# Moving the cumulative-forget columns of phase A from ScalarE to GpSimd

## The chip, the cores and the metric

The kernel runs on one core of a Trainium2 chip. The metric is the device time of one launch in microseconds. Three timed executions of the kernel before gave 3679.14, 3681.48 and 3682.51 us; the median is 3681.48 us. Engines are named PE (TensorE), ACT (ScalarE), DVE (VectorE), POOL (GpSimd) and SP (SyncE, which here only issues DMAs).

## What is computed

One step of a one-layer streaming encoder, on 1024 prompt frames and 64 sample frames. The part that matters here is the forgetting attention: each key carries, beside its 64 values, a 65th one, the negated running sum of the log forget values.

```python
logf = log_sigmoid(f_logit + b_f)
c_all = cumsum(concat([logf_past, logf]), axis=1)          # per head
s = einsum('bqhd,bkhd->bhqk', q_blk, k_all)
s = s + cq[..., :, None] - c_k[:, :, None, :]              # c of the query minus c of the key
p = softmax(where(key_pos <= qpos, s, -inf)); o = p @ v_all
conv = silu(layer_norm(depthwise_conv31(a * sigmoid(gate)) + b_dw))
x = x + concat([attn, conv]) @ w_out
x = x + peer_ffn(rms_norm(x, g_ffn))                       # 16 of 16384 experts for each of 8 heads
```

## The kernel before

The kernel runs three phases one after the other, each closed by a barrier of all engines. Phase A (`phase_a`) projects the frames with `w_in` and computes the depthwise convolution; phase B is the attention and `w_out`; phase C is the expert layer, which gathers rows of the expert tables by indirect DMA. The change lies in phase A alone.

Phase A goes over nine blocks of 128 frames: a hardware loop over b = 0 to 7 for the prompt, then the same code once for the 64 sample frames. Each engine has its own instruction stream for the loop and waits for the others through counting semaphores; the order within an engine is the order of the code. For one block:

- PE transposes the normalised frames (L431), then multiplies them by the columns of `w_in` in the order gate, a, f, k, q, v (L457). Each product of eight steps goes into a PSUM bank of its own. After k, PE transposes the convolution input `u` (L463). Inside v, before its first step, PE forms the running sum of the log forget values: a triangular matrix times `logf` plus the last row of the sum so far, `cum` (L453, L454). After four of v's eight steps it transposes the 65-wide keys `k_aug` (L424), for which it waits on the semaphore `kaug_ready`.
- ACT copies results from PSUM to SBUF, scales, and computes the sigmoid, exp and log. At L384 to L386 it writes the running sum out of PSUM three times: negated into the 65th column of `k_aug`, into `cum` (which PE reads in the next block), and into `c.cum` (which phase B reads). Behind these stand the copies of the queries (L388), of the transposed keys (L348) and of the values (L391), and the scaled transposes of the next block (L365).
- DVE forms `u` (L482) and runs the convolution: 4 first taps (L493), then 30 taps for each of 4 channel groups, 120 SCALAR_TENSOR_TENSOR instructions (L496), each of which reads two tensors in SBUF: the shifted input `uT` and the sum so far in `convT`. PE is meanwhile in the second half of the same block and the first half of the next.
- POOL computes the reciprocal root for the norm of the next block with a power (L307), and the small pieces of the log-sigmoid (L312 to L320) on tiles of 128x8.
- SP loads the frames and stores keys and values.

`Chain` counts an engine's own dependent instructions; `chain.wait` is a wait followed by a semaphore increment.

Of the kernel before, what the change touches and what calls it, by code (L numbers as in the profile page):

```python
# [19 lines left out]
ALU = mybir.AluOpType  # L20
# [114 lines left out]
def phase_a(nc, s, d, g, c):  # L135
    with ExitStack() as ctx:
# [148 lines left out]
        @block.gpsimd  # L285
        def _(pool):
            chain = Chain(pool, pool_chain, held=pool_held)
            chain.link(nc.gpsimd.memset(g.ident[:, :], 0.0))
            nc.gpsimd.affine_select(out=g.ident[:, :], in_=g.ident[:, :], compare_op=ALU.not_equal, fill=1.0,
                                    base=0, pattern=[[-1, P]], channel_multiplier=1).then_inc(consts, 1)  # L290
            nc.gpsimd.memset(g.neg_half[:, :], -0.5)
            chain.link(nc.gpsimd.memset(upto[:, :], 1.0))

            nc.gpsimd.affine_select(out=upto[:, :], in_=upto[:, :], compare_op=ALU.is_ge, fill=0.0,
                                    base=0, pattern=[[1, P]], channel_multiplier=-1).then_inc(consts, 1)
            chain.link(nc.gpsimd.memset(last_row[:, :], 0.0))
            nc.gpsimd.affine_select(out=last_row[:, :], in_=last_row[:, :], compare_op=ALU.not_equal, fill=1.0,
                                    base=1 - P, pattern=[[0, P]], channel_multiplier=1).then_inc(consts, 1)
            pool.wait_ge(past_here, 48)
            pool.wait_ge(cum_ready, 1)  # L300
            nc.gpsimd.tensor_scalar(k_aug[:, :, s.HD], cum_past[:, :], -1.0, None, ALU.mult).then_inc(kaug_ready, 1)
            SETUP_LINKS = chain.n
            LINKS = 3

            def rms_scale(b):
                chain.wait(ms_ready, b + 1)
                nc.gpsimd.tensor_tensor(out=rstd[:, :], in0=ms[:, :], in1=g.neg_half[:, :], op=ALU.pow).then_inc(rstd_ready, 1)  # L307

            def log_forget(b, blk):

                chain.wait(ez_ready, b + 1)
                chain.link(nc.gpsimd.tensor_scalar(pz[:, 0, :], ez[:, :], 1.0, -1.0, ALU.add, ALU.add))  # L312
                nc.gpsimd.tensor_tensor(out=pz[:, 1, :], in0=ez[:, :], in1=pz[:, 0, :], op=ALU.subtract)
                chain.wait(ln_ready, b + 1)
                chain.link(nc.gpsimd.tensor_scalar(pz[:, 3, :], z[:, :], 0.0, None, ALU.min))
                chain.link(nc.gpsimd.tensor_tensor(out=pz[:, 2, :], in0=ln[:, :], in1=pz[:, 1, :], op=ALU.add))
                chain.wait(cum_psum, b + 1)
                nc.gpsimd.tensor_tensor(out=logf[:, :], in0=pz[:, 3, :], in1=pz[:, 2, :], op=ALU.subtract).then_inc(logf_ready, 1)
                chain.wait(logf_ready, 2 * b + 2)
                nc.gpsimd.tensor_copy(blk(logfs), logf[:, :]).then_inc(logf_ready, 1)  # L320

            pool.sem_inc(logf_ready, 1)
            rms_scale(0)
            with pool.Fori(0, s.NB) as b:
                chain.at(SETUP_LINKS + b * LINKS)
                blk = lambda t: t[:, bass.ds(b, 1), :].rearrange("p a n -> p (a n)")
                rms_scale(b + 1)
                log_forget(b, blk)
                assert chain.n == LINKS
            chain.at(SETUP_LINKS + s.NB * LINKS)  # L330
            log_forget(s.NB, lambda t: t[:, s.NB, :])

        @block.scalar
        def _(act):
            chain = Chain(act, act_chain)

            act.wait_ge(setup_psum, 3)
            nc.scalar.copy(tapsT[:, :, :], ps[:, Q_, 0:s.CCH * s.TAPS].rearrange("p (c j) -> p c j", c=s.CCH)).then_inc(setup_sb, 1)
            nc.scalar.copy(c.vecT[:, :], ps[:, K_, 0:NVEC]).then_inc(setup_sb, 1)
            nc.scalar.copy(stateT[:, :, :], ps[:, V_, 0:s.CCH * HALO].rearrange("p (c j) -> p c j", c=s.CCH)).then_inc(setup_sb, 1)  # L340
            act.wait_ge(cum_psum, 1)
            nc.scalar.copy(cum_past[:, :], ps[:, F_, s.H:2 * s.H]).then_inc(cum_ready, 1)

            def keys_out(kcount, kb):
                act.wait_ge(kT_psum, kcount)
                for i in range(2):
                    src = ps[0:s.HD + 1, KTB + i, :].rearrange("p (h t) -> p h t", t=P)
                    ins = nc.scalar.copy(c.keysT[:, 4 * i:4 * i + 4, bass.ds(kb * P, P)], src)  # L348
                ins.then_inc(kT_ready, 1)

            def row_scale(b):
                act.wait_ge(x_here, 16 * (b + 1))
                chain.link(nc.scalar.activation(xn[:, :], x[:, :], ACT.Square, accum_out=ss[:, :]))
                nc.scalar.activation(ms[:, :], ss[:, :], ACT.Copy, bias=RMS_EPS, scale=1.0 / s.D).then_inc(ms_ready, 1)  # L354

            def normed(b):
                act.wait_ge(rstd_ready, b + 1)
                nc.scalar.mul(xn[:, :], x[:, :], rstd[:, 0:1]).then_inc(xn_ready, 1)

            def iteration(b, kb, q_dst, v_dst, cum_dst, prepare_next):  # L360
                act.wait_ge(setup_sb, 2)
                for i in range(s.DCH):
                    if i % 4 == 0:
                        act.wait_ge(hT_psum, 2 * b + i // 4 + 1)
                    nc.scalar.mul(hT[:, i, :], ps[:, HB + i // 4, (i % 4) * P:(i % 4 + 1) * P], c.g_mix[:, i:i + 1]).then_inc(hT_ready, 1)  # L365
                if prepare_next:
                    row_scale(b + 1)
                act.wait_ge(proj_psum, NPROJ * b + 1)
                act.wait_ge(u_ready, b + 1)
                nc.scalar.activation(sig[:, :], ps[:, GATE, :], ACT.Sigmoid).then_inc(sig_ready, 1)  # L370
                if prepare_next:
                    normed(b + 1)
                act.wait_ge(z_ready, b + 1)
                act.wait_ge(logf_ready, 2 * b + 1)
                chain.link(nc.scalar.activation(az[:, :], z[:, :], ACT.Abs))
                nc.scalar.activation(ez[:, :], az[:, :], ACT.Exp, scale=-1.0).then_inc(ez_ready, 1)
                act.wait_ge(ez_ready, b + 1)
                nc.scalar.activation(ln[:, :], ez[:, :], ACT.Ln, bias=1.0).then_inc(ln_ready, 1)
                act.wait_ge(proj_psum, NPROJ * b + 4)
                act.wait_ge(kT_psum, PAST + b)  # L380
                act.wait_ge(k_stored, 16 * b + 16)
                nc.scalar.copy(k_aug[:, :, 0:s.HD], ps[:, K_, :].rearrange("p (h e) -> p h e", e=s.HD)).then_inc(k_ready, 1)
                act.wait_ge(cum_psum, PAST + b + 1)
                nc.scalar.mul(k_aug[:, :, s.HD], ps[:, F_, s.H:2 * s.H], -1.0).then_inc(kaug_ready, 1)  # L384
                nc.scalar.copy(cum[:, :], ps[:, F_, s.H:2 * s.H]).then_inc(cum_ready, 1)
                nc.scalar.copy(cum_dst, ps[:, F_, s.H:2 * s.H])  # L386
                act.wait_ge(proj_psum, NPROJ * b + 5)
                nc.scalar.mul(q_dst, ps[:, Q_, :], s.HD ** -0.5).then_inc(q_ready, 1)  # L388
                keys_out(PAST + b + 1, kb)
                act.wait_ge(proj_psum, NPROJ * b + 6)  # L390
                nc.scalar.copy(v_dst, ps[:, V_, :]).then_inc(v_ready, 1)  # L391

            keys_out(PAST, s.NB)
            for free in (q_ready, k_ready, v_ready):
                act.sem_inc(free, 1)
            row_scale(0)
            normed(0)
            SETUP_LINKS, LINKS = chain.n, 2
            with act.Fori(0, s.NB) as b:
                chain.at(SETUP_LINKS + b * LINKS)  # L400
                iteration(b, b, c.queries[:, bass.ds(b, 1), :].rearrange("p a n -> p (a n)"),
                          c.values[:, bass.ds(b, 1), :].rearrange("p a n -> p (a n)"),
                          c.cum[:, bass.ds(b, 1), :].rearrange("p a n -> p (a n)"), True)
                assert chain.n == LINKS
            chain.at(SETUP_LINKS + s.NB * LINKS)
            iteration(s.NB, s.SAMPLE_KB, c.queries[:, s.NB, :], c.values[:, s.SAMPLE_KB, :], c.cum[:, s.NB, :], False)

        @block.tensor
        def _(pe):
# [1030 lines left out]
```

## Time and profile before

| | |
|---|---|
| median of the three timed runs | 3681.48 us |
| the profiled execution, its own time | 3681.48 us |
| its span, first to last instruction | 3679.7 us |
| PE busy | 3124.3 us (85%) |
| DVE busy | 2404.6 us (65%) |
| POOL busy | 1429.1 us (39%) |
| ACT busy | 937.5 us (25%) |
| phase A | 0 to about 395 us |
| phase B | about 395 to 867 us |
| phase C | about 867 to 3680 us |

The span is what the trace shows; the time holds 1.8 us more, which lie around it. A row of the timeline has the start, the length, the engine and line, the operation with output and input, the count, and in brackets the idle time before it with the engine that ended it. PEld is the loading of PE's weights, which overlaps its products. The length that a row gives for an instruction includes time in which it waits inside for its operands. Line numbers are those of the kernel before.

### The profile page before, as it was taken

What the parts mean: (1) busy time and instruction counts of PE and PEld (TensorE: products, weight loads), DVE (VectorE), ACT (ScalarE), POOL (GpSimd) and SP (SyncE); (2) the same over time, 40 slices, a digit from 0 to 9 for tenths busy, and PEclk for the clock granted to TensorE, in tenths of its full rate; (3) what the DMA queues carried; (4) which work ended last, traced back from release to release, by engine and by line L of the source; (5) the groups of instructions that cost most, each with busy time, mean ns of one, the idle gap of its engine ahead of it and who ended that gap; (6) DMA issues with size and microseconds to landing.
All of it is one profiled execution on the core that took longest, in us unless ns stands there. A gap on an engine that the chain in (4) does not pass through costs nothing.

```text
span 3679.7 us, 31785 instructions
## 1 busy us (share of the span) xinstructions
PE 3124.3 (85%) x9015; PEld 1588.6 (43%) x9015; DVE 2404.6 (65%) x6578; ACT 937.5 (25%) x2395; POOL 1429.1 (39%) x1256
## 2 busy tenths in 40 slices
PE   8999799986888888888888888888888788888887
PEld 4444466664443344443433344344433343343432
DVE  4888534445766666666666666666666766666684
ACT  3333222221322222222222222222222222222221
POOL 1232111012444444444444444444444444444442
PEclk9999899988999999999999999999999999999998
DMA  4010211008999999999999999999999999999997
GB/s 148 23 31 15 78 35 35 18 32 308 421 421 421 421 414 422 419 403 421 421 421 411 422 415 411 416 421 418 413 416 417 417 411 422 390 413 421 421 411 303
DMA packets 196458, 1204.99 MB, mean 327 GB/s; under 512 B 31252, under 2 KB 41512, under 8 KB 57057
## 3 DMA queue, kind: packets, MB, share of 16 engines
q0 software_dynamic: 156672, 1140.92, 75.1%
q1 hardware_dynamic: 39649, 62.47, 5.0%
q8 instruction: 58, 0.95, 0.1%
q14 instruction: 79, 0.65, 0.0%
HBM read 1184.80 MB, written 18.51 MB: 327 GB/s over the span
## 4 chain that ended last, share of the span: by engine, by line
DMA 45%; PE 20%; issue 6%; DVE 3%; ACT 2%; POOL 1%; POOLq 0%; SPq 0%; DVEq 0%
DMA uv_rows<-in_uv_emb,experts 45%; PE ps L1104 17%; PE ps L1076 3%; ACT diag L1183 2%; DVE top_scores L1246 1%; POOL uv_rows L1038 1%; DVE uv_rows L1309 1%; DVE act_c L1326 0%; ACT xnT_c L1147 0%; DVE dots L1309 0%; PE ps L1065 0%; DMA uv_rows<-in_sub_keys 0%; PE ps L1083 0%; DVE top_keys L1251 0%; DVE best_ij L1284 0%
## 5 line engine op out<-in xcount | busy, mean ns | idle before, releaser
L1104 PE MATMUL ps<-uv_rows,diag 128*128 128x512 f32 (+1 forms) x4352 | 2053.2, 627 | 437.6 <-ACT diag L1183 437.6
L1309 DVE CUSTOM_DVE_ANT_0 uv_rows<-uv_rows,xn_c 128x1024 f32<-128x1024 f32 x1088 | 1333.5, 1226 | 876.5 <-DMA uv_rows<-in_uv_emb,experts 876.3
L1038 POOL DMA_INDIRECT uv_rows<-in_uv_emb,experts x1088 | 1253.8, 1152 | 1529.3 <-PE ps L1104 1425.7
L1104 PEld LDWEIGHTS ps<-uv_rows,diag 128*128 128x128 f32 (+1 forms) x4352 | 830.9, 196 | 1545.4 <-issue 1001.3
L1183 ACT ACTIVATE diag<-ident,act_c 128x128 f32<-128x128 f32 x1024 | 327.1, 391 | 317.1 <-DVE act_c L1326 314.1
L1173 ACT ACTIVATE gelu_c<-dots 128x4 f32<-128x4 f32 x272 | 56.1, 206 | 1192.2 <-DVE dots L1309 1192.0
L457 PE MATMUL ps<-w_in_sb,hT_a 128*128 128x512 f32 (+1 forms) x864 | 334.0, 540 | 11.3 <-ACT hT_a L365 11.3
L496 DVE SCALAR_TENSOR_TENSOR convT<-uT_a,tapsT,convT 128x128 f32 (+1 forms) x1080 | 276.4, 339 | 0.0
L1076 PE MATMUL ps<-w_pq_sb,xnT_c 128*128 128x256 f32 x1152 | 261.9, 380 | 9.3 <-ACT xnT_c L1147 9.3
L1076 PEld LDWEIGHTS ps<-w_pq_sb,xnT_c 128*128 128x128 f32 x1152 | 218.3, 190 | 65.9 <-issue 28.6
L457 PEld LDWEIGHTS ps<-w_in_sb,hT_a 128*128 128x128 f32 x864 | 150.7, 191 | 169.1 <-issue 151.9
L307 POOL TENSOR_TENSOR rstd_a<-ms_a,neg_half 128x1 f32<-128x1 f32 x9 | 84.8, 9417 | 180.8 <-ACT ms_a L354 180.8
L717 PE MATMUL ps<-w_out_sb,catT 128*128 128x512 f32 x288 | 137.2, 627 | 1.1 <-DVE catT L850 1.0
L711 PE MATMUL ps<-values,probsT 128*128 128x64 f32 x672 | 95.1, 293 | 30.7 <-ACT probsT L782 18.0
L711 PEld LDWEIGHTS ps<-values,probsT 128*128 128x128 f32 x672 | 93.3, 210 | 46.9 <-ACT probsT L782 23.7
L773 ACT ACTIVATE probs<-scores,neg_row_max 128x256 f32<-128x256 f32 (+3 forms) x72 | 57.1, 793 | 200.4 <-DVE neg_row_max L817 200.2
L815 DVE TENSOR_SCALAR_CACHE_REDUCE scores<-ps,cum_b 128x256 f32<-128x256 f32 (+3 forms) x72 | 60.3, 837 | 58.9 <-PE ps L697 57.8
L1152 ACT COPY q_c<-ps 128x256 f32<-128x256 f32 x72 | 26.8, 372 | 270.5 <-PE ps L1076 270.5
L1173 ACT ACT_TABLE_LOAD x71 | 91.1, 1283 | 14.0 <-DVE dots L1309 12.7
L695 PE MATMUL ps<-keysT,qT_b 65*128 65x256 f32 (+1 forms) x272 | 90.8, 455 | 1.6 <-ACT qT_b L795 1.2
L1167 ACT ACT_TABLE_LOAD x70 | 89.8, 1283 | 1.2
L1309 DVE DVE_READ_ACCUMULATOR2_ANT dots<- 128x1 f32 x1088 | 90.0, 83 | 0.0
(177 smaller groups left out, 1890.6 us busy)
## 6 DMA issues: line engine op xcount, KB each, us to landing
uv_rows<-in_uv_emb,experts POOLq DMA_INDIRECT x1088, 16.0
w_in_sb<-in_w_in SPq DMA_DIRECT2D x5, 2048.0 KB, 14.5
w_pq_sb<-in_w_pq SPq DMA_DIRECT2D x8, 1024.0 KB, 11.8
x_rows<-x_b SPq DMA_DIRECT2D x9, 512.0 KB, 4.9
xn_rows<-xn_b SPq DMA_DIRECT2D x9, 512.0 KB, 2.6
xn_c<-xn_rows SPq DMA_DIRECT2D x9, 512.0 KB, 8.0
x_a<-in_x_prompt SPq DMA_DIRECT2D x8, 512.0 KB, 3.7
xres_b<-in_x_prompt SPq DMA_DIRECT2D x8, 512.0 KB, 4.2
```

The source lines that it names most:

```text
L457: ins = pe.matmul(ps[:, BANK_OF[name], 0:width], hT[:, i, :], w_in[:, i, lo:lo + width], start=(i == 0), stop=(i == s.DCH - 1))
L496: ins = nc.vector.scalar_tensor_tensor(out=dst, in0=src, scalar=tapsT[:, i, j:j + 1], in1=dst, op0=ALU.mult, op1=ALU.add)
L695: ins = pe.matmul(out, qT[:, h, :], c.keysT[:, h, kb0 * P + at:kb0 * P + end], start=True, stop=at != masked_from)
L711: ins = pe.matmul(ps[:, O_, h * s.HD:(h + 1) * s.HD], probsT[:, i * P:(i + 1) * P], c.values[:, kb0 + i, h * s.HD:(h + 1) * s.HD], start=( ...
L717: ins = pe.matmul(ps[:, X1_ + half, :], catT[:, i, :], w_out[:, i, half * BANK:(half + 1) * BANK], start=(i == s.CCH), stop=(i == s.CCH - 1))
L1038: nc.gpsimd.indirect_dma_start(out=rows[:, m % RING, :], out_offset=None, in_=d.uv_emb[0], in_offset=bass.IndirectOffsetOnAxis(ap=experts[ ...
L1076: ins = pe.matmul(ps[:, Q_, 0:PAIR], xnT[:, x, :], w_pq[:, x, h * PAIR:(h + 1) * PAIR], start=(x == 0), stop=(x == s.DCH - 1))
L1104: ins = pe.matmul(ps[0:r, ACC_OF(b) + half, :], diag[:, m % DIAGS, 0:r], rows[:, m % RING, s.D + half * BANK:s.D + (half + 1) * BANK], sta ...
L1167: nc.scalar.activation(exps[:, h, :], best[:, r % 2, :], ACT.Exp, bias=nbest[:, r % 2:r % 2 + 1], accum_out=expsum[:, h:h + 1]).then_inc(e ...
L1173: nc.scalar.activation(gelu[:, n % 2, ks], dots[:, n % 2, ks], ACT.Gelu).then_inc(gelu_ready, 1)
L1183: nc.scalar.mul(diag[:, m % DIAGS, 0:r], source[:, 0:r], act_w[:, n % 2, k:k + 1]).then_inc(diag_ready, 1)
L1309: nc.vector.tensor_tensor_reduce(out=row, in0=row, in1=xn[:, block_of(n) % 2, :], scale=1.0, scalar=0.0, op0=ALU.mult, op1=ALU.add, accum_ ...
```

## The change

GpSimd takes over two of ScalarE's three writes of the running sum. ScalarE now only copies it from PSUM to `cum`; GpSimd, which doesn't read PSUM, waits for that copy (`cum_ready`) and then writes `c.cum` and the 65th column of `k_aug` from `cum` in SBUF. ScalarE waits, before it overwrites `cum`, for `kaug_ready` of the block before.

```diff
@@ gpsimd
+            def cum_columns(b, blk):
+                chain.wait(cum_ready, PAST + b + 1)
+                nc.gpsimd.tensor_copy(blk(c.cum), cum[:, :])
+                chain.wait(kT_psum, PAST + b)
+                nc.gpsimd.tensor_scalar(k_aug[:, :, s.HD], cum[:, :], -1.0, None, ALU.mult).then_inc(kaug_ready, 1)
...
                 log_forget(b, blk)
+                cum_columns(b, blk)
...
             log_forget(s.NB, lambda t: t[:, s.NB, :])
+            cum_columns(s.NB, lambda t: t[:, s.NB, :])
@@ scalar, iteration
                 act.wait_ge(cum_psum, PAST + b + 1)
-                nc.scalar.mul(k_aug[:, :, s.HD], ps[:, F_, s.H:2 * s.H], -1.0).then_inc(kaug_ready, 1)
+                act.wait_ge(kaug_ready, PAST + b)
                 nc.scalar.copy(cum[:, :], ps[:, F_, s.H:2 * s.H]).then_inc(cum_ready, 1)
-                nc.scalar.copy(cum_dst, ps[:, F_, s.H:2 * s.H])
                 act.wait_ge(proj_psum, NPROJ * b + 5)
```

ScalarE's stream in the loop, from the copy of the keys to that of the queries, before the change:

```order
L382 COPY k_aug<-ps 128x8x64 [waits k_stored]
L384 ACTIVATE k_aug<-ps 128x8 [waits cum_psum]
L385 COPY cum_a<-ps 128x8
L386 ISA
L386 COPY cum<-ps 128x8
L387 REGISTER_ALU
L388 ISA [waits proj_psum]
L388 ACTIVATE queries<-ps 128x512
```

and after it:

```order
L390 COPY k_aug<-ps 128x8x64 [waits k_stored]
L393 COPY cum_a<-ps 128x8 [waits kaug_ready,cum_psum]
L394 REGISTER_ALU
L395 ISA [waits proj_psum]
L395 ACTIVATE queries<-ps 128x512
```

The two other writes and a register instruction are gone, and the copy to `cum` has one wait more.

GpSimd's stream at the end of the loop, before:

```order
L318 TENSOR_TENSOR logf_a<-pz_a 128x8 [waits pool_chain_a,cum_psum]
L45 ISA
L320 ISA [waits logf_ready]
L320 COPY logfs<-logf_a 128x8
L324 REGISTER_ALU
L324 COMPARE_AND_BRANCH
```

and after:

```order
L318 TENSOR_TENSOR logf_a<-pz_a 128x8 [waits pool_chain_a,cum_psum]
L45 ISA
L320 ISA [waits logf_ready]
L320 COPY logfs<-logf_a 128x8
L324 REGISTER_ALU [waits cum_ready]
L324 COPY cum<-cum_a 128x8
L326 TENSOR_SCALAR k_aug<-cum_a 128x8 [waits kT_psum]
L330 REGISTER_ALU
L330 COMPARE_AND_BRANCH
```

The copy and the negation stand behind everything that GpSimd does for the block and ahead of the power of the next one. The streams of PE, DVE and SP keep their instructions and their order.

## Rows read from the trace of the kernel before

**Rows 1.** Busy time by stretch (us, busy and count of each engine, clock, DMA share, GB/s): phase A.
```profile
0.00:396.00 396.00, 357.08 (x1099) 179.90 (x1099) 301.11 (x1155) 128.61 (x258) 99.34 (x77) 0.99 0.16 51
```

**Rows 2.** Waits in phase A, us in total, times, longest: PE's longest.
```profile
PE ps L457 <- ACT hT_a L365: 11.3, 8, 1.7
```

**Rows 3.** Timeline of block 0 around the running sum: DVE, ACT, PE.
```profile
47.55 31.60 DVE L496 SCALAR_TENSOR_TENSOR convT<-uT_a,tapsT,convT 128x128 f32 x120
...
52.86 0.19 ACT L384 ACTIVATE k_aug<-ps 128x8 f32<-128x8 f32 x1 [4.95 <-PE ps L454]
...
52.98 0.18 ACT L386 COPY cum<-ps 128x8 f32 x1
53.16 0.60 ACT L388 ACTIVATE queries<-ps 128x512 f32 x1
...
55.77 0.14 PEld L424 LDWEIGHTS ps<-ident,k_aug 128*65 128x65 f32 x1 [0.24 <-issue]
56.20 1.04 PE L424 MATMUL ps<-ident,k_aug 128*65 128x128 f32 x8
```

**Rows 4.** Timeline of POOL in block 0, then two of its lines, ns min/median/max.
```profile
47.63 0.38 POOL L315 TENSOR_SCALAR pz_a<-z_a 128x8 f32<-128x8 f32 x1 [0.85 <-ACT ln_a L378]
48.20 0.29 POOL L316 TENSOR_TENSOR pz_a<-ln_a,pz_a 128x8 f32<-128x8 f32 x1 [0.18 <-POOL pz_a L315]
...
49.27 0.25 POOL L320 COPY logfs<-logf_a 128x8 f32 x1 [0.27 <-POOL logf_a L318]
...
L315 POOL TENSOR_SCALAR pz_a<-z_a x9: 243/247/382, 47.6 to 368.3; 128x8 f32<-128x8 f32 x9
L320 POOL COPY logfs<-logf_a x9: 191/191/248, 49.3 to 369.6; 128x8 f32 x8, 128x8 f32<-128x8 f32 x1
```

**Rows 5.** Timeline of setup: POOL negates the past sum, PE takes it.
```profile
12.68 0.28 POOL L301 TENSOR_SCALAR k_aug<-cum_past 128x8 f32<-128x8 f32 x1 [9.73 <-ACT cum_past L342]
13.01 1.97 PE L424 MATMUL ps<-ident,k_aug 128*65 128x128 f32 x8 [0.71 <-POOL k_aug L301]
```

**Rows 6.** POOL's power in block 1, DVE behind its stream, and the power's nine lengths.
```profile
67.85 11.73 POOL L307 TENSOR_TENSOR rstd_a<-ms_a,neg_half 128x1 f32<-128x1 f32 x1 [18.32 <-ACT ms_a L354]
79.18 0.22 DVE L502 COPY uT_a<-uT_a 128x120 f32<-128x120 f32 x1
...
L307 POOL TENSOR_TENSOR rstd_a<-ms_a,neg_half x9: 555/11859/12374, 17.5 to 310.8; 128x1 f32<-128x1 f32 x9
```

**Rows 7.** Timeline of phase C: two gathers of POOL, and DVE beside the first.
```profile
1681.20 2.33 POOL L1038 DMA_INDIRECT uv_rows<-in_uv_emb,experts  x1 [0.30 <-issue]
1681.49 1.22 DVE L1309 CUSTOM_DVE_ANT_0 uv_rows<-uv_rows,xn_c 128x1024 f32<-128x1024 f32 x1
...
2007.78 1.19 POOL L1038 DMA_INDIRECT uv_rows<-in_uv_emb,experts  x1 [0.30 <-issue]
```

**Rows 8.** Timeline, blocks 1 and 2: PE's key transposes, DVE's next stream.
```profile
96.94 1.04 PE L424 MATMUL ps<-ident,k_aug 128*65 128x128 f32 x8
...
126.97 0.69 DVE L486 COPY uT_a<-ps 128x512 f32<-128x512 f32 x1 [5.50 <-PE ps L463]
...
128.84 31.59 DVE L496 SCALAR_TENSOR_TENSOR convT<-uT_a,tapsT,convT 128x128 f32 x120
```

**Rows 9.** Timeline of the sample block; then DMA, KB each, us to landing.
```profile
370.73 23.59 DVE L496 SCALAR_TENSOR_TENSOR convT<-uT_a,tapsT,convT 128x64 f32<-128x64 f32 x120
...
379.65 1.04 PE L424 MATMUL ps<-ident,k_aug 128*65 128x128 f32 x8
...
384.77 0.53 SPq L251 DMA_DIRECT2D out<-values  x1
...
395.19 0.37 SPq L592 DMA_DIRECT2D xres_b<-in_x_prompt  x1
...
out<-values SPq DMA_DIRECT2D x1, 128.0 KB, 2.3
```

More of the change, by code:

```diff
@@ L358, in normed, with iteration @@
                 nc.scalar.mul(xn[:, :], x[:, :], rstd[:, 0:1]).then_inc(xn_ready, 1)
-            def iteration(b, kb, q_dst, v_dst, cum_dst, prepare_next):
+            def iteration(b, kb, q_dst, v_dst, prepare_next):
                 act.wait_ge(setup_sb, 2)
@@ L401, in _ @@
                 iteration(b, b, c.queries[:, bass.ds(b, 1), :].rearrange("p a n -> p (a n)"),
-                          c.values[:, bass.ds(b, 1), :].rearrange("p a n -> p (a n)"),
-                          c.cum[:, bass.ds(b, 1), :].rearrange("p a n -> p (a n)"), True)
+                          c.values[:, bass.ds(b, 1), :].rearrange("p a n -> p (a n)"), True)
                 assert chain.n == LINKS
             chain.at(SETUP_LINKS + s.NB * LINKS)
-            iteration(s.NB, s.SAMPLE_KB, c.queries[:, s.NB, :], c.values[:, s.SAMPLE_KB, :], c.cum[:, s.NB, :], False)
+            iteration(s.NB, s.SAMPLE_KB, c.queries[:, s.NB, :], c.values[:, s.SAMPLE_KB, :], False)
         @block.tensor
```

## The prediction

> **What bounds the kernel now.** I read three views of phase A, the only stretch that the change touches: the busy time by stretch, the list of waits, and the timeline of single blocks. In phase A PE is busy 357 of 396 us at a granted clock of 0.99 of full speed [rows 1], and its only repeated wait inside the loop is for ACT's scaled transposes: 11.3 us over 8 blocks [rows 2]. DVE is next with 301 us. DVE's streams of blocks 0 and 2 start at 47.55 and 128.84 us [rows 3, 8], so a block takes 40.6 us; DVE works in some 34 of them, and ahead of each convolution it waits for PE, 5.50 us in block 2 [rows 8]. PE sets the pace, and ACT (129 us) and POOL (99 us) are in waiting most of the time. The end of the phase is DVE's: its last stream ends at 370.73 + 23.59 = 394.32 us, and phase B begins at 395.19 [rows 9]. So an edit of ACT and POOL counts only through what it makes PE (or, in the last block, the barrier) wait for.
>
> **What is removed.** ACT loses two writes per block, 0.19 and 0.18 us, which overlap; from the first one to the queries' copy it takes 53.16 - 52.86 = 0.30 us [rows 3], and one copy of 0.16 to 0.19 stays. It gains some 0.15 us per block, 1.3 us over nine. None of it lies on the path. ACT idled 4.95 us ahead of these writes, and behind them it comes to wait for PE's key transposes and then for v. The scaled transposes that PE does wait for [rows 2] begin behind the copy of v, which no ACT work can bring forward. Value: 0, with an end at -1.3 us.
>
> **What is added on the way to PE.** Before, `kaug_ready` came with ACT's first write, at 52.86 + 0.19 = 53.05 us. PE asks for the keys when it loads them, at 55.77 [rows 3], 2.7 us later. That is the cover: four of v's eight steps. Now, in the same block:
> - ACT copies to `cum` from 52.86, up to 0.19: 53.05. Handing it on takes 0.18, which is what POOL's own handover from L315 to L316 took [rows 4]: 53.23.
> - POOL copies 128x8: 0.19 us as in the median of L320, 0.25 us as in block 0 [rows 4]: 53.48. A gap as large as 0.18: 53.66.
> - POOL negates: 0.28 us in the setup [rows 5], 0.38 us for the same form in block 0 [rows 4]: 54.04. PE follows 0.05 us later (13.01 - 12.68 - 0.28 [rows 5]): 54.09.
>
> That is 1.7 us ahead of 55.77. If each of the two waited a whole instruction of DVE longer (31.60/120 = 0.26 us apart), it would be 54.6, still 1.2 us ahead. ACT's new wait, for `kaug_ready` of the block before, was satisfied about a block earlier. Behind the two on POOL stands only the power of the next block, whose input comes at 67.85 [rows 6]. The writes to `c.cum` are read in phase B alone. Value of the whole: 0 us, if POOL can run these two where they now stand.
>
> **Where they now stand is the open question.** They come at about 53.2, in the middle of DVE's stream from 47.55 to 79.15 [rows 3]. In the other blocks the order is the same, so they come at the same place, between 5 and 6 us into the stream. The trace has two answers on what POOL can do there.
> - Four small instructions of POOL ran inside that stream in block 0, from 47.63 to 49.52 (three stand in rows 4), on 128x8 tiles and of the same kinds as the new ones: a scalar operation 0.38 us instead of 0.247, a copy 0.25 instead of 0.191. They lost 0.05 to 0.14 us each. DVE did not change its pace of 0.26 us.
> - The power, on 128x1, starts at 67.85 in the same stream and takes 11.73 us. It ends at 79.58, 0.43 us after the stream. Alone it takes 0.56 us. Seven more are like it, the median is 11.86 us [rows 6]; each ends together with its block's stream. In none of some 43 changes from one DVE instruction to the next did it get in.
>
> In phase C the gather, which POOL also issues, mostly waits only until the DVE instruction of the moment ends (1.19 us), but once it missed that point and waited for the next one as well: 2.33 us, to just behind 1681.49 + 1.22 [rows 7]. So getting in between two back-to-back DVE instructions is not assured.
>
> The Trainium skill ("SBUF — State Buffer", section "Who interferes with whom") says that a DVE instruction with two SBUF inputs contends with a GpSimd instruction that reads SBUF, and that the later one blocks until the first has finished. By that rule each new instruction waits for one DVE instruction at most and the sum stays 0. The small instructions of block 0 agree with it; the power's 11.73 us, some 43 DVE instructions long, do not.
>
> The bounds for one new instruction are therefore 0 us and the rest of the stream, 79.15 - 53.2 = 26 us. I take 0.05 to 0.14 us, because the nearest rows have the same operation, shape and stream; the power differs in kind and shape. That they differ only in the moment (0 to 2 us into the stream against 20) is what could make this wrong, since the new ones come at 5.5.
>
> **The sum.** 0 for ACT, 0 for POOL, 0 for the last block, which has the same order and the same cover ahead of PE's 379.65 [rows 9]. Span 3679.7, with 1.8 around it 3681.5 us, which is also the median of the runs before. I count a difference below 0.2%, 7.4 us, as none. Own range of this case 3674 to 3689.
>
> **Rival 1, the new instructions starve as the power does (slower).** Then POOL's copy waits to the end of the stream, PE waits for the keys with it, and everything of PE behind them starts late. Block 0: the copy ends about 0.19 us after 79.15, then 0.18, then 0.33 to PE [rows 5]: PE at 79.85 instead of 56.20, 23.65 us late. From then on DVE's stream and PE's second half no longer overlap. From the keys to the next start of DVE it is 126.97 - 96.94 = 30.0 us, to the stream 1.9, the stream 31.6, to the keys 0.7 [rows 8]: 64.2 us per block against 40.6, 23.6 us each. Eight blocks: 189 us. In the sample block the keys come at 394.32 + 0.7 = 395.0 instead of 379.65, so the store of the values would be issued at 400.1 instead of 384.77 and land 2.3 later, at 402.4 [rows 9]; with the barrier some 8 us more than now. Sum 197 us: 3879 us. PE would stand still 24 of 64 us; eight key transposes took 1.97 us after idling and 1.04 in the loop [rows 5, 3], so a slower clock after each stop could add 1 to 5 us per block: up to about 3920. The power itself would then find DVE idle and take 0.56 us, which helps nobody, since PE is the one that waits. For it: eight rows of rows 6. Against it: rows 4. It decides from the point where the delay is longer than the 1.7 us of cover.
>
> **Rival 2, only some of them starve.** A block costs 23.6 us, the sample block alone 8 us (3689). For it: the one gather of rows 7 that missed. Against it: the stream is so regular that it should go one way in all blocks. Three to four blocks would be 3750 to 3775.
>
> **Rival 3, ACT's relief reaches PE (faster).** At most 1.3 us by the sum above, 3680: no difference that can be told. More than 0.2% would need a wait that I don't see in the rows.
>
> **Chances.** Cover holds: 0.70, of which 0.05 faster and 0.04 slower by more than 0.2% for something unseen, 0.61 within. Rival 1: 0.24. Rival 2: 0.06, slower. Rival 3 lies in the first. So faster 0.05, same 0.61, slower 0.34. The likeliest is 3681.5. Its own range leaves out 0.3 and more, so the range goes up through rival 2 into the lower half of rival 1: 3672 to 3890.
>
> **What would show it.** Right: in the timeline after, POOL's new copy and negation take 0.2 to 0.4 us each at about 53.2 and 53.6; PE's key transposes of block 0 stay at 56.2 and the blocks 40.6 us apart; the list of waits has no entry of PE for `k_aug` on POOL beyond the setup; phase B begins at 395. Wrong by rival 1: the copy takes 20 to 26 us and ends with the stream, PE waits 23 us per block for POOL, the power falls to 0.56 us, phase B begins near 590. If the copy is short but the negation long (or the other way round), the op and not the moment decides. A change of the total without a change of phase A's length would mean that something outside this argument moved.

## The result

The changed kernel takes 3895.16 us in the median (3882.94 to 3906.98, 4 runs) against 3681.99 us of the kernel before (3679.14 to 3683.60, 4 runs): ratio 1.0576, 95% interval 1.0542 to 1.0611. It is slower by 213 us. The forecast was 3681.5 us, no change, in a range of 3672 to 3890 us; what happened is the prediction's rival 1, to which it gave a chance of 0.24 and a time of 3879 us.

The four timed runs lie on two levels, two near 3883 us and two near 3907 at a mean granted clock of 0.929 and 0.923 of full speed, so that the median lies between the levels; why there are two stays open, as only the lower has a trace. The traced execution took 3885.32 us with a span of 3883.6 us, 203.9 us more than before.

Line numbers of the changed kernel are higher by up to 8: the convolution's taps are L502, the key transposes L430; the two instructions moved to POOL are L324 (copy) and L326 (negation). First the busy time by stretch in the changed kernel: phase A, then phases B and C, whose stretches start 202 us later than before. The columns are those of rows 1.

```profile
0.00:600.00 600.00, 377.37 (x1107) 191.34 (x1107) 302.02 (x1155) 126.54 (x240) 231.26 (x99) 0.83 0.11 35
597.19:1069.00 471.81, 413.42 (x1952) 295.03 (x1953) 190.30 (x416) 122.41 (x263) 68.79 (x84) 0.91 0.16 53
1069.00:3883.60 2814.60, 2352.58 (x5965) 1112.27 (x5963) 1913.27 (x5008) 685.51 (x1874) 1258.54 (x1097) 0.95 1.00 412
```

Against [rows 1], DVE works as much as before (302 and 301 us), ACT 2 us less, and PE 20 us more: some 2 us belong to the 2.8 us of phase B at the end of the stretch, and 18 us to phase A, where PE ran at a lower granted clock, 0.83 instead of 0.99 of full speed. POOL is "busy" for 231 us instead of 99. Phase A is longer by 202 us; phase B (471.81 us in both) and phase C keep their lengths to within 2 us.

The timeline of the changed kernel in blocks 0 and 1, for DVE, POOL and PE (start, length, engine, line, operation; in brackets the idle time before it):

```profile
46.66 31.58 DVE L502 SCALAR_TENSOR_TENSOR convT<-uT_a,tapsT,convT 128x128 f32 x120
...
46.64 0.48 POOL L315 TENSOR_SCALAR pz_a<-z_a 128x8 f32<-128x8 f32 x1 [0.85 <-ACT ln_a L386]
48.38 0.25 POOL L320 COPY logfs<-logf_a 128x8 f32 x1 [0.27 <-POOL logf_a L318]
52.37 25.92 POOL L324 COPY cum<-cum_a 128x8 f32 x1 [3.74 <-ACT cum_a L393]
78.26 0.31 POOL L326 TENSOR_SCALAR k_aug<-cum_a 128x8 f32<-128x8 f32 x1
91.50 0.57 POOL L307 TENSOR_TENSOR rstd_a<-ms_a,neg_half 128x1 f32<-128x1 f32 x1 [12.93 <-ACT ms_a L362]
...
51.79 3.68 PE L463 MATMUL ps<-w_in_sb,hT_a 128*128 128x512 f32 x8
78.62 1.97 PE L430 MATMUL ps<-ident,k_aug 128*65 128x128 f32 x8 [23.15 <-POOL k_aug L326]
80.39 4.12 PE L463 MATMUL ps<-w_in_sb,hT_a 128*128 128x512 f32 x8
...
110.06 0.69 DVE L492 COPY uT_a<-ps 128x512 f32<-128x512 f32 x1 [7.24 <-PE ps L469]
111.93 31.59 DVE L502 SCALAR_TENSOR_TENSOR convT<-uT_a,tapsT,convT 128x128 f32 x120
```

The copy of 128x8 starts at 52.37 and ends at 78.29, together with DVE's stream (46.66 + 31.58 = 78.24); "held" below means this, that an instruction of POOL has started and is shown busy but ends only with the stream. The negation behind it takes 0.31 us. PE, which was to take the keys at 56.20 [rows 3], takes them at 78.62, after 23.15 us of waiting. The power, 11.73 us before [rows 6], takes 0.57 us. In the same stream the copy L320, the same operation on the same shape, had taken 0.25 us four microseconds earlier. PE's second half of v, 4.12 us here at 80.39, had taken 3.60 us in the kernel before:

```profile
57.07 3.60 PE L457 MATMUL ps<-w_in_sb,hT_a 128*128 128x512 f32 x8
```

The list of waits in phase A of the changed kernel, and the copy's nine lengths (ns, min/median/max) with its last one in the sample block:

```profile
PE ps L430 <- POOL k_aug L326: 185.1, 8, 23.2
PE ps L463 <- ACT hT_a L373: 11.2, 8, 1.6
...
L324 POOL COPY cum<-cum_a x9: 190/25904/25922, 52.4 to 579.0; 128x8 f32 x8, 128x8 f32<-128x8 f32 x1
...
573.06 23.63 DVE L502 SCALAR_TENSOR_TENSOR convT<-uT_a,tapsT,convT 128x64 f32<-128x64 f32 x120
578.98 0.19 POOL L324 COPY cum<-cum_a 128x8 f32<-128x8 f32 x1 [9.47 <-ACT cum_a L393]
```

Eight waits of 23 us make 185.1 of the 202 us. The wait for ACT is what it was [rows 2]. The last two rows show something that rival 1 did not say: in the sample block, where DVE's instructions are 64 wide, the copy stands 5.9 us inside the stream and takes 0.19 us.

### The profile page after: what moved, and what is told of

The parts are those of the page before. It is cut to its first block, busy times and chain, and to the rows that moved or that the text cites. A ratio compares the mean times of both kernels' runs of the same rounds, so it can differ in the third digit from the quotient of the medians.

```text
span 3883.6 us, 31812 instructions
## 1 busy us (share of the span) xinstructions
PE 3141.5 (81%) x9015; PEld 1597.1 (41%) x9015; DVE 2405.6 (62%) x6578; ACT 934.5 (24%) x2377; POOL 1556.3 (40%) x1274
## 4 chain that ended last, share of the span: by engine, by line
DMA 41%; PE 20%; issue 6%; DVE 3%; ACT 2%; POOL 0%; POOLq 0%; SPq 0%; DVEq 0%
DMA uv_rows<-in_uv_emb,experts 41%; PE ps L1110 17%; PE ps L1082 3%; ACT diag L1189 2%; DVE top_scores L1252 1%; DVE uv_rows L1315 1%; DVE act_c L1332 0%; POOL uv_rows L1044 0%; ACT xnT_c L1153 0%; DVE dots L1315 0%; PE ps L1071 0%; PE ps L1089 0%; DMA uv_rows<-in_sub_keys 0%; DVE top_keys L1257 0%; PE ps L1117 0%
## 5 line engine op out<-in xcount | busy, mean ns | idle before, releaser
L463 PE MATMUL ps<-w_in_sb,hT_a 128*128 128x512 f32 (+1 forms) x864 | 344.1, 552 | 11.2 <-ACT hT_a L373 11.2
L502 DVE SCALAR_TENSOR_TENSOR convT<-uT_a,tapsT,convT 128x128 f32 (+1 forms) x1080 | 276.3, 336 | 0.0
L324 POOL COPY cum<-cum_a 128x8 f32 (+1 forms) x9 | 207.4, 23050 | 82.0 <-ACT cum_a L393 82.0
L430 PE MATMUL ps<-ident,k_aug 128*65 128x128 f32 x80 | 18.8, 410 | 185.8 <-POOL k_aug L326 185.1
L430 PEld LDWEIGHTS ps<-ident,k_aug 128*65 128x65 f32 x80 | 15.1, 217 | 193.0 <-POOL k_aug L326 191.7
```

The costliest lines, as they stand in the source:

```text
L324: nc.gpsimd.tensor_copy(blk(c.cum), cum[:, :])
L463: ins = pe.matmul(ps[:, BANK_OF[name], 0:width], hT[:, i, :], w_in[:, i, lo:lo + width], start=(i == 0), stop=(i == s.DCH - 1))
L502: ins = nc.vector.scalar_tensor_tensor(out=dst, in0=src, scalar=tapsT[:, i, j:j + 1], in1=dst, op0=ALU.mult, op1=ALU.add)
```

## The experiments

Two questions: is the hold by DVE's stream the whole cause, and what lets some POOL instructions in and others not? "Start of phase B" is the row of SP's first load of that phase, 395.19 us before and 597.19 us in the changed kernel; runs of one kernel lie up to 54 us apart in these comparisons, so the length of phase A tells more than one total.

**One half alone: the copy on POOL, the key column back on ACT.**

```diff
 def cum_columns(b, blk):
     chain.wait(cum_ready, PAST + b + 1)
-    nc.gpsimd.tensor_copy(blk(c.cum), cum[:, :])
-    chain.wait(kT_psum, PAST + b)
-    nc.gpsimd.tensor_scalar(k_aug[:, :, s.HD], cum[:, :], -1.0, None, ALU.mult).then_inc(kaug_ready, 1)
+    nc.gpsimd.tensor_copy(blk(c.cum), cum[:, :]).then_inc(cum_kept, 1)
...
+    nc.scalar.mul(k_aug[:, :, s.HD], ps[:, F_, s.H:2 * s.H], -1.0).then_inc(kaug_ready, 1)
-    act.wait_ge(kaug_ready, PAST + b)
+    act.wait_ge(cum_kept, b + 1)
```

> Half of the change: GpSimd only copies the running sum to c.cum, ScalarE writes the 65th key column again. Theory L (a GpSimd instruction that reads SBUF is held by DVE's stream of two-input instructions, and the time is lost only because PE waits for what stands behind it): the copy still takes about 26 us in each prompt block, PE waits for nothing of GpSimd, the time is that of the kernel before, 3680 to 3685 us. Rival R (a held GpSimd instruction costs by itself, through ScalarE's wait or the power behind it): 3700 us or more.

3685.38 us (3679.70 to 3702.62, 10 runs), ratio to the kernel before 0.9985, 0.9949 to 1.0021. The copy's lengths in it:

```profile
L325 POOL COPY cum<-cum_a x9: 294/25846/25869, 54.0 to 377.3; 128x8 f32 x8, 128x8 f32<-128x8 f32 x1
```

It is held as long as in the changed kernel, and phase B starts at 395.36 us. Being held costs nothing by itself; the 202 us come from PE waiting for what is held.

**The other half: the negation on POOL, the copy back on ACT.**

```diff
 def cum_columns(b, blk):
     chain.wait(cum_ready, PAST + b + 1)
-    nc.gpsimd.tensor_copy(blk(c.cum), cum[:, :])
     chain.wait(kT_psum, PAST + b)
...
+    nc.scalar.copy(cum_dst, ps[:, F_, s.H:2 * s.H])
```

> The other half: GpSimd only negates the running sum into the 65th key column, ScalarE writes c.cum again. Theory L: the negation, a scalar operation of the kind that took 0.38 us early in the same stream, now stands first and takes about 26 us; the whole loss stays, 3875 to 3910 us. Rival K (the kind of instruction decides: a copy is held, a scalar operation gets in): the negation takes 0.3 to 0.4 us, 3680 to 3685 us.

3884.13 us (one run), phase B at 595.82. Now the negation is first:

```profile
L325 POOL TENSOR_SCALAR k_aug<-cum_a x9: 290/25897/25929, 53.4 to 577.8; 128x8 f32<-128x8 f32 x9
PE ps L431 <- POOL k_aug L325: 183.3, 8, 22.9
```

Copy, scalar operation and power are all held for the rest of the stream. The kind of POOL's instruction, on which my choice between the two groups of rows rested, decides nothing.

**A stream with one SBUF tensor input.** The kernel leaves out the sum over the taps; each tap writes its own product.

```diff
-    ins = nc.vector.scalar_tensor_tensor(out=dst, in0=src, scalar=tapsT[:, i, j:j + 1], in1=dst, op0=ALU.mult, op1=ALU.add)
+    ins = nc.vector.tensor_scalar(dst, src, tapsT[:, i, j:j + 1], c.b_dw[:, i:i + 1], ALU.mult, ALU.add)
```

> The changed kernel, with the 30 later taps of the convolution as tensor_scalar instructions, which read one tensor in SBUF instead of two (the sum over the taps is left out). The first tap, in that form, keeps nearly the same pace, 0.26 us. Theory L: GpSimd's copy and negation take 0.2 to 0.4 us, PE's waits for the keys vanish, 3675 to 3690 us. Rival D (any dense stream of DVE holds GpSimd): the copy takes about 26 us again, 3870 to 3910 us.

3703.30 us (one run, among runs of the kernel before from 3673.72 to 3727.17), phase B at 397.18. DVE's stream and POOL's copy:

```profile
46.76 30.88 DVE L502 TENSOR_SCALAR convT<-uT_a,tapsT,vecT 128x128 f32 x120
52.48 0.19 POOL L324 COPY cum<-cum_a 128x8 f32 x1 [3.79 <-ACT cum_a L393]
52.65 0.28 POOL L326 TENSOR_SCALAR k_aug<-cum_a 128x8 f32<-128x8 f32 x1
```

At nearly the same pace (30.88/120 = 0.257 us) and place, the copy takes 0.19 us. The total missed the expected 3675 to 3690 us, but phase A is only 2 us longer than before. So a dense stream alone doesn't hold POOL; the instruction that fills it matters. The two streams differ in the second tensor read from SBUF, but also in the operation and in the dependence on the tap before, which no run here separates.

**A memset on DVE ahead of each tap.** The computation is complete.

```diff
 for j in range(s.TAPS):
+    if j > 0:
+        nc.vector.memset(pause[:, j:j + 1], 0.0)
     for i in range(s.CCH):
```

> The changed kernel, with a memset of 128x1 on DVE ahead of each of the 30 later taps, so that the stream of two-input instructions has an instruction without an SBUF input after every four. Theory L: GpSimd gets in at the next memset, so its copy takes at most 1.3 us and is followed by a short negation; PE doesn't wait or waits under 1 us per block; DVE's stream grows by 30 times 0.06 to 0.1 us, 2 to 3 us of its 5.5 us of slack; 3680 to 3695 us. Rival D (the stream must really pause): the copy takes 26 us or more, 3880 us or more.

3684.51 us (3679.10 to 3696.27, 10 runs), ratio to the kernel before 0.9970, 0.9937 to 1.0003; phase B at 394.89. A memset, and the two instructions' lengths:

```profile
48.55 0.06 DVE L498 MEMSET pause_a<- 128x1 f32 x1
48.80 1.14 DVE L505 SCALAR_TENSOR_TENSOR convT<-uT_a,tapsT,convT 128x128 f32 x4
...
L325 POOL COPY cum<-cum_a x9: 192/237/294, 53.1 to 376.4; 128x8 f32 x8, 128x8 f32<-128x8 f32 x1
L327 POOL TENSOR_SCALAR k_aug<-cum_a x9: 257/350/359, 53.4 to 376.6; 128x8 f32<-128x8 f32 x9
```

One small instruction without an SBUF input after every four is enough: the changed kernel is rid of its 202 us, and the memsets fit in with hardly any time of their own (a tap comes every 1.06 us instead of 1.05). It shows the cause, the unbroken stream, and the repair; it is no faster than the kernel before. Whether the missing SBUF input of the memset opens the way, or any change of instruction would, the run doesn't say.

The Trainium skill ("SBUF — State Buffer", section "Who interferes with whom") has a pair of conditions: two SBUF inputs on DVE, and a GpSimd instruction that reads SBUF. These two runs agree with the first, and the memsets on POOL further down, 0.10 us each in the stream, with the second. By the page's rule (section "Summary: rules for kernel authors") that the second one waits until the first finishes, the hold would have been one DVE instruction; in a stream without a pause it was 98 of them.

**Probes for the moment: 16 and 64 extra copies on POOL in the kernel before**, behind the log-forget work, the 16 also with the taps in reverse.

```diff
     nc.gpsimd.tensor_copy(blk(logfs), logf[:, :]).then_inc(logf_ready, 1)
+    for i in range(16):                       # 64 in the third
+        nc.gpsimd.tensor_copy(probe[:, i, :], g.ident[:, 0:s.H])
...
-    for j in range(s.TAPS):
+    for t in range(s.TAPS):                   # the reversed one
+        j = s.TAPS - t if t > 0 else 0
```

> A probe in the kernel before: 16 more copies of 128x8 on GpSimd in each block, right behind its log-forget work, into a tile that nobody reads. They find from which moment of DVE's stream GpSimd is held. Theory A (age: GpSimd gets in while the stream is young, and is held once it has run for a number of instructions): in block 0, where the copies start 2 us into the stream, a few take 0.25 us and one takes over 25 us; in the other blocks, where they start 2.5 us ahead of the stream, the first ones take 0.2 us, some get in behind the start, and the last ones are held or done. Rival O (only the first four operations of block 0 get in for a reason of their own): the first extra copy is held at once. Nobody waits for the copies but the power, so both say 3680 to 3690 us.

> The same probe, and the taps of the convolution taken in reverse (30 down to 1), so that the early part of the stream reads at other offsets. Theory A: the same number of copies gets in as without the reversal. Rival T (the offset of the tap decides, small offsets let GpSimd in): the log-forget operations of block 0 are held from the start, up to 31 us, and PE waits for them in block 0; the copies get in towards the end of the stream. 3680 to 3690 us by A, some 25 us more by T.

> The probe with 64 copies instead of 16: 16 took 2.05 us, so 64 take about 8 us and reach from 2.4 us ahead of DVE's stream to over 5 us into it, unless one is held. Theory H (a sequence that is under way when the stream begins keeps getting in): the copies go on through the stream's start, each 0.25 to 0.26 us, one per DVE instruction, until they are done; so neither the age of the stream nor its density excludes GpSimd. Rival A (the stream's age decides): some copy 1 to 5 us into the stream is held for 25 us or more. Time 3680 to 3730 us.

They took 3716.49, 3726.03 and 3705.11 us (one run each), with phase B at 425.02, 425.25 and 424.67. The first two missed the expected time, and their question too, since the 16 copies never ran inside a stream, and answered another. POOL and DVE in block 0 of the first one:

```profile
47.44 31.42 POOL L316 TENSOR_SCALAR pz_a<-z_a 128x8 f32<-128x8 f32 x1 [0.86 <-ACT ln_a L381]
...
47.15 31.59 DVE L499 SCALAR_TENSOR_TENSOR convT<-uT_a,tapsT,convT 128x128 f32 x120
```

This is the very instruction that took 0.38 us in the kernel before, where it started 0.08 us into the stream (47.63 against 47.55, [rows 4, 3]). Here it started 0.29 us into it and was held to the end; PE waited 27.7 us for the log forget values, most of the 30 us by which phase A grew, and the same in all three runs. With reversed taps it started 0.31 us in and was held the same (31.39 us), so the offset of the taps isn't it. In the third run it started 0.80 us in and was held for 30.90 us. The 64 copies reached into the streams of the later blocks. POOL and DVE in block 2 of that run:

```profile
155.96 14.29 POOL L323 COPY probe_a<-ident 128x8 f32<-128x8 f32 x64
178.58 11.75 POOL L308 TENSOR_TENSOR rstd_a<-ms_a,neg_half 128x1 f32<-128x1 f32 x1 [8.32 <-ACT ms_a L357]
...
158.31 31.59 DVE L499 SCALAR_TENSOR_TENSOR convT<-uT_a,tapsT,convT 128x128 f32 x120
```

They were under way when the stream began, went on to 170.25, 11.9 us into it, one for each DVE instruction, and DVE kept its 31.59 us. The power, which came alone 8.3 us later, was held to the end. So the age of the stream doesn't exclude POOL: here a sequence without gaps kept getting in, and an instruction that came alone was shut out. It is not a full rule, as some that came alone did get in (see what stays open).

**The copy moved within DVE's period by three memsets on POOL** (in the kernel with only the copy on POOL).

```diff
+    for i in range(3):
+        nc.gpsimd.memset(pause[:, i:i + 1], 0.0)
     nc.gpsimd.tensor_copy(blk(c.cum), cum[:, :]).then_inc(cum_kept, 1)
```

> As the run with the copy alone on GpSimd, with three memsets of 128x1 on GpSimd ahead of the copy, so that the copy arrives some 0.1 us later within DVE's period of 0.26 us. In the runs so far the small instructions that got in asked for their input (0.126 us after their start) between 0.24 us behind the start of a DVE instruction and 0.02 us behind that of the next; those that were held asked between 0.04 and 0.24 us behind it; the copy alone at 0.15. Theory Ph (the place within the period decides): three memsets move the copy to about 0.25 to 0.02 us, it gets in, 0.2 to 0.3 us in all or most blocks. Rival H (only an instruction that follows at once on another that got in, or that was there before the stream, gets in): the copy is held for about 25.8 us in all eight blocks wherever in the period it comes. Nobody waits for the copy: 3675 to 3700 us by both, on the undisturbed level of this chip.

3681.24 us (one run), phase B at 393.40.

```profile
51.97 0.16 POOL L327 MEMSET pause_a<- 128x1 f32 x3 [2.94 <-ACT cum_a L397]
52.13 25.78 POOL L328 COPY cum<-cum_a 128x8 f32 x1
```

Held in all eight blocks. The memsets, which read nothing, ran in the stream unhindered. I take an instruction to ask for its input 0.126 us after its start, an estimate (the held power ends 0.43 us behind the stream and takes 0.56 alone, which leaves 0.13); for copies compared with copies, another figure would move all of them alike. By it, the memsets moved the copy's request to 0.214 to 0.239 us behind the start of a DVE instruction, just short of the 0.24 us where I had wanted it, so the place within the period isn't excluded by this run alone. The 64 copies, which asked at 0.189 to 0.204 us in the 128-wide streams and got in each time, lie between copies that were held at 0.155 and at 0.214 us; that speaks against it.

**Other widths: 127 and 96 columns in the changed kernel.** The kernels leave out the later taps for the last frame, or the last 32 frames, of each block.

```diff
+    n = 127 if rows == P else rows            # 96 in the second
-    ins = nc.vector.scalar_tensor_tensor(out=dst, in0=src, scalar=tapsT[:, i, j:j + 1], in1=dst,
+    ins = nc.vector.scalar_tensor_tensor(out=dst[:, 0:n], in0=src[:, 0:n], scalar=tapsT[:, i, j:j + 1], in1=dst[:, 0:n],
                                          op0=ALU.mult, op1=ALU.add)
```

> The changed kernel, with the convolution's later taps 127 columns wide instead of 128 (the last frame of each block gets only its first tap). In the sample block, 64 wide, GpSimd's copy took 0.19 us in the middle of the stream. Theory P (the stream's period of 0.2625 us is a whole number of both engines' cycles, so the same side wins each time): with another period the copy gets in within some instructions, under 3 us, 3680 to 3700 us. Rival W (the width decides through the time that is left free between two instructions): 127 is as 128, the copy takes 25 us, 3870 to 3910 us.

> The changed kernel with the later taps 96 columns wide (the last 32 frames of each block get only their first tap); 128 and 127 wide held the copy, 64 wide (the sample block) did not. Theory W (a longer instruction leaves no opening, a shorter one does, and the border lies between 64 and 127): tells on which side 96 lies. If it is like 64: copy under 0.6 us, PE without waits, 3670 to 3700 us. If it is like 127: the copy is held for the rest of a stream that is now 27.6 us long, some 21.5 us, and the time 3830 to 3870 us.

3877.76 and 3866.07 us (one run each). POOL's copy at 127 columns, then, from the trace at 96, the copy and the stream beside it:

```profile
L324 POOL COPY cum<-cum_a x9: 191/25756/25765, 80.1 to 581.8; 128x8 f32 x8, 128x8 f32<-128x8 f32 x1
```

```profile
53.43 21.94 POOL L324 COPY cum<-cum_a 128x8 f32 x1 [3.49 <-ACT cum_a L393]
...
47.72 27.60 DVE L503 SCALAR_TENSOR_TENSOR convT<-uT_a,tapsT,convT 128x96 f32 x120
```

In seven blocks at 127 columns the copy was held; in block 0 the scalar operation L315 was held for 30.63 us already, and the copy came behind the stream. At 96 columns the hold is as complete as at 128 and ends with the stream; only at 64, in the sample block of every run with an instruction of POOL there, do all of them get in. So the border lies between 64 and 96, as far as the sample block can stand for the others. A common multiple of the two engines' cycles, the reason that I had for trying 127, is not it.

**A better version, twice.** PE's one wait in the loop is for ACT [rows 2], and ACT loads a table for 1.28 us ahead of the scaled transposes that PE waits for. In the kernel before (busy us and mean ns of one, then the idle time ahead of it):

```profile
L365 ACT ACT_TABLE_LOAD x8 | 10.3, 1283 | 0.3 <-issue 0.2
```

The first try put a scaled copy of one column ahead of the wait for v, to load the table in idle time; the second took ACT's first block out of its loop.

```diff
+    if prepare_next:
+        nc.scalar.mul(early[:, 0:1], g.neg_half[:, :], c.g_mix[:, 0:1])
     act.wait_ge(proj_psum, NPROJ * b + 6)
```

```diff
-    with act.Fori(0, s.NB) as b:
+    iteration(0, 0, c.queries[:, 0, :], c.values[:, 0, :], c.cum[:, 0, :], True)
+    with act.Fori(0, s.NB - 1) as i:
+        b = i + 1
```

> Not about the cause, but a better version from what the profile shows: PE's only wait in phase A is for ScalarE's scaled transposes, 11.3 us over 8 blocks, and ahead of them ScalarE loads a table for 1.28 us in 8 of 9 blocks. The kernel before, with a scaled copy of one column ahead of ScalarE's wait for v, where it idles 2.4 us. If that moves the table load into the idle time, PE's wait falls from 1.5 to about 0.3 us in 7 blocks, and the time by 8 to 9 us, 3673 us, ratio 0.9976. If the load is not on the path, or falls elsewhere, nothing changes, ratio 1.000.

> The better version once more: the kernel before, with ScalarE's first block taken out of its loop (the same instructions, written once more), so that the loop is entered with the same table as it is left, and needs no table load at its head. The scaled column of the try before stood in the loop and left the load where it was. If the load at the head is what PE waits for: the loop has one table load less per block, PE's wait for the scaled transposes falls from 11.3 to about 3 us, phase A ends some 9 us earlier (386 instead of 395 us), ratio 0.9975. If something else holds PE there (the copy of v ahead of it): the load goes and the wait stays, ratio 1.000.

The first did nothing: 3690.88 us, ratio 0.9974 (0.9943 to 1.0004), phase B at 396.56, PE's wait 12.0 us; the load still stood ahead of the scaled transposes, at the head of the loop. In the second it is gone. ACT and PE at the change from block 1 to block 2 of that kernel:

```profile
100.48 0.59 ACT L391 COPY values<-ps 128x512 f32 x1 [2.36 <-PE ps L459]
100.97 2.18 ACT L365 ACTIVATE hT_a<-ps,vecT 128x128 f32<-128x128 f32 x8
...
100.21 1.04 PE L433 MATMUL ps<-ident,xn_a 128*128 128x128 f32 x8
101.39 8.85 PE L459 MATMUL ps<-w_in_sb,hT_a 128*128 128x512 f32 x20
...
385.67 0.37 SPq L594 DMA_DIRECT2D xres_b<-in_x_prompt  x1
```

Phase B starts at 385.67 instead of 395.19 us, and PE waits 0.2 us instead of 11.3. In the timed runs the ratio is 0.9976 (0.9939 to 1.0013; 3661.99 to 3715.92 us against 3672.08 to 3725.04 on the same chip). The 9.5 us are plain in the trace; the ratio of the timed runs is of that size, but at their spread it can't be told from no change.

## Why the prediction was wrong

- **That PE bounds phase A and an edit counts only through its waits** held. ACT's relief was worth nothing, as the kernel with only the copy on POOL shows (ratio 0.9985, 0.9949 to 1.0021).
- **The cover of 1.7 us** was right if the two instructions take 0.2 to 0.4 us each. With the memsets on DVE they take 0.24 and 0.35 us in the median and PE waits for neither.
- **The step that failed is the choice between the two bounds**, 0 and the rest of the stream, 26 us. The copy took 25.9 us, the upper bound. I chose by operation and shape, and named the moment as what could make it wrong. The moment isn't quite it either: copies get in 11.9 us into a stream if they were running when it began, and a scalar operation that comes 0.29 us into it is shut out. The first of the four instructions of rows 4 came at the stream's start, 0.08 us into it, and the others followed it closely. The new copy came alone, as the power did.
- **I read the cause from a row with one instance.** All four favourable instructions belong to one block of one execution; the power had seven held instances in seven blocks (the prediction counts eight; two of the nine powers ran outside the streams, in 0.57 and 0.56 us). The count spoke for rival 1.
- **Rival 1's sum.** 189 us for eight blocks at full clock: the wait, 23.15 us against 23.65, was right; the blocks grew by more. The first and the last stream are 573.06 - 46.66 = 526.4 us apart instead of 370.73 - 47.55 = 323.2, which is 25.4 us per block against 23.6. The other 1.8 us lie within the 1 to 5 us that the rival allowed for a slower clock after each stop, and most of them show in block 0: eight key transposes 1.97 us instead of 1.04, v's second half 4.12 instead of 3.60. The 8 us for the sample block didn't come, since nothing is held there. 197 forecast, 202 measured in phase A.
- **The range** ended at 3890 us and the median is 3895, outside. It covered only the lower half of a rival whose own sum reached to 3920.
- **Rival 2** (some blocks only) and **rival 3** (a gain by ACT) did not happen.

What stays open: the exact condition under which an instruction that comes alone is let in. Two cases that look alike went opposite ways, in block 0 of the run with three memsets and in block 0 of the run with 127 columns:

```profile
46.27 31.60 DVE L506 SCALAR_TENSOR_TENSOR convT<-uT_a,tapsT,convT 128x128 f32 x120
47.26 0.27 POOL L317 TENSOR_SCALAR pz_a<-z_a 128x8 f32<-128x8 f32 x1 [0.58 <-ACT ln_a L389]
...
46.13 31.45 DVE L503 SCALAR_TENSOR_TENSOR convT<-uT_a,tapsT,convT 128x127 f32 x120
47.06 30.63 POOL L315 TENSOR_SCALAR pz_a<-z_a 128x8 f32<-128x8 f32 x1 [0.78 <-ACT ln_a L386]
```

In both, the instruction of POOL ahead of it had got in at the start of the stream. In the run with 96 columns one got in 0.5 us into the stream of block 0 (0.386 us long), after 0.76 us of idling. Open too is what about DVE's instruction counts, its second SBUF tensor or its operation.

## What to carry to other kernels

Before an instruction goes to GpSimd, look at what DVE runs at the moment at which it will arrive: if that is an unbroken stream of instructions with two tensors in SBUF (here 96 to 128 columns wide), take the end of the stream as the time at which a GpSimd instruction that reads SBUF finishes, and ask who waits for it. A long "busy" time of a tiny GpSimd instruction that ends together with a DVE stream is this hold, even where it costs nothing now. If the work must stand there, one small DVE instruction without an SBUF input every few instructions opened the way here at almost no cost, and a write-only instruction of GpSimd, here a memset of 128x1, wasn't held at all.

## What the runs showed of the hardware that was not expected

- A 128x8 copy of GpSimd was held for 25.9 us, some 98 DVE instructions of 0.263 us, although each DVE instruction but the last ended in that time; DVE's pace didn't change.
- Copies without gaps that were running when the stream began got in once per DVE instruction, up to 11.9 us into it, each shown 0.32 us long.
- With DVE instructions 64 columns wide (0.197 us each, in the sample block) GpSimd was never held; with 96, 127 and 128 columns it was.
- An instruction 0.2 us later at the start of a stream was held for 31.4 us instead of taking 0.38: the kernel before stands some 30 us from that in block 0, in its log-forget work.
